# Hybrid decoder layer on 8 cores: the samples' keys and values rewritten as bf16 in memory ahead of the attention

**Trace summary.** The page is one execution under the profiler, slowest core; times in us unless marked ns, Lnnn a source line. Parts: engine busy times, 40 slices in busy tenths (PEclk is TensorE's granted clock), DMA queues, the critical chain, the costliest instruction groups (busy, mean ns, idle before and its releaser), DMA issues.

```text
span 2214.9 us, 36467 instructions; the slowest of 8 cores (2196.8 to 2214.9 us)
## 1 busy us (share of the span) xinstructions
PE 1897.6 (86%) x12844; PEld 1157.6 (52%) x12844; DVE 1074.8 (49%) x2312; ACT 617.4 (28%) x1347; POOL 338.2 (15%) x366
## 2 busy tenths in 40 slices
PE   6998423799979987779958997999999999999992
PEld 2454212466655654446635664666666666666661
DVE  6944988522283045443675445344343334333368
ACT  2122432421143144331343330230131132033134
POOL 2014610013310011113310000000000000001331
PEclk9999666799999986669979999999999999999996
DMA  9612100687786479996213344343442433444504
GB/s 167 103 41 48 39 1 11 178 156 128 130 149 127 77 123 171 167 171 110 39 20 61 69 72 66 57 79 50 84 78 50 73 69 68 86 76 80 108 28 135
DMA packets 57601, 196.16 MB, mean 89 GB/s; under 512 B 6032, under 2 KB 13072, under 8 KB 56784
## 3 DMA queue, kind: packets, MB, share of 16 engines
q0 software_dynamic: 44704, 165.64, 44.9%
q1 hardware_dynamic: 12720, 28.19, 4.0%
HBM read 343.81 MB, written 15.49 MB: 162 GB/s over the span
## 4 chain that ended last, share of the span: by engine, by line
PE 70%; DVE 12%; DMA 9%; issue 5%; ACT 2%; POOL 0%; DVEq 0%; ACTq 0%; POOLq 0%; SPq 0%
PE psb L822 29%; PE psb L696 16%; PE psb L838 7%; PE psb L857 5%; PE psb L521 5%; DMA ws<-kTs 4%; DVE RT L1142 4%; DVE TS L1142 2%; DMA ws<-vs 1%; DMA ws<-w_down 1%; PE psb L715 1%; DMA wx<-vs 1%; PE psb L550 1%; PE psb L551 1%; PE psb L745 1%
## 5 line engine op out<-in xcount | busy, mean ns | idle before, releaser
L822 PE MATMUL psb<-AT,ws 128*128 128x364 bf16 (+1 forms) x4080 | 638.8, 318 | 9.1 <-ACT GE L1100 9.1
L822 PEld LDWEIGHTS psb<-AT,ws 128*128 128x128 bf16 x4080 | 398.2, 98 | 249.0 <-issue 11.3
L1142 DVE TENSOR_TENSOR RT<-RT,psb 128x364 f32<-128x364 f32 (+1 forms) x288 | 138.7, 529 | 218.3 <-PE psb L838 116.8
L838 PE MATMUL psb<-ACTG,ws 128*128 128x364 bf16 (+1 forms) x1344 | 215.2, 320 | 18.3 <-DVE RT L1142 10.8
L838 PEld LDWEIGHTS psb<-ACTG,ws 128*128 128x128 bf16 x1344 | 131.4, 98 | 101.5 <-issue 24.3
L696 PE MATMUL psb<-AT,ws 128*128 128x364 bf16 (+1 forms) x1056 | 167.8, 321 | 1.3 <-ACT AT L1086 0.8
L1543 DVE CAST UE<-psb 128x364 bf16<-128x364 f32 x88 | 43.1, 531 | 250.4 <-PE psb L822 250.4
L1523 DVE SCALAR_TENSOR_TENSOR CA<-GE,CW,CA 128x128 f32<-128x128 f32 (+3 forms) x264 | 135.9, 570 | 52.5 <-ACT CA L1120 47.9
L1611 POOL TENSOR_TENSOR LNT<-LNT,RT 128x728 f32<-128x728 f32 (+2 forms) x70 | 124.0, 1771 | 193.7 <-DVE RT L1142 153.7
L696 PEld LDWEIGHTS psb<-AT,ws 128*128 128x128 bf16 x1056 | 103.7, 98 | 65.1 <-issue 3.8
L1006 ACT ACTIVATE LNT<-RT 128x728 f32<-128x728 f32 (+2 forms) x80 | 60.1, 751 | 275.2 <-DVE LNT L1142 215.7
(11 more groups left out here) (252 smaller groups left out, 2582.9 us busy)
## 6 DMA issues: line engine op xcount, KB each, us to landing
ws<-w_gate POOLq DMA_DIRECT2D x22, 1024.0 KB, 8.4
ws<-w_up POOLq DMA_DIRECT2D x22, 1024.0 KB, 8.8
ws<-w_down POOLq DMA_DIRECT2D x32, 512.0 KB, 6.7
ws<-kTs POOLq DMA_DIRECT2D x10, 1024.0 KB, 28.3
ws<-vs POOLq DMA_DIRECT2D x10, 1024.0 KB, 25.9
RT<-xr SPq DMA_DIRECT2D x4, 2180.0 KB, 21.6
ws<-w_out POOLq DMA_DIRECT2D x8, 1024.0 KB, 11.7
ws<-w_k POOLq DMA_DIRECT2D x8, 1024.0 KB, 13.9
```

The costliest lines, as they stand in the source:

```text
L822: ins = pe.matmul(out=bank(t)[:, 0:c1 - c0], lhsT=W[:, kc, (f % 2) * 128:(f % 2) * 128 + 128], rhs=AT[:, kc, c0:c1], start=(kc == 0), stop ...
L838: ins = pe.matmul(out=bank(t)[:, 0:c1 - c0], lhsT=W[:, fl, (mo % 2) * 128:(mo % 2) * 128 + 128], rhs=ACTG[gi % 2][:, fl, c0:c1], start=(fl ...
L1142: tt = lambda out, a, b, op: dve.tensor_tensor(out=out, in0=a, in1=b, op=op)
```

**Timings so far.**

| | before |
|---|---|
| time, median of 2 | 2220.03 us (2219.04 to 2221.01) |
| profiled execution: time, span of its slowest core | 2216.44 us, 2214.9 us |
| spans of the 8 cores | 2196.8 to 2214.9 us |
| busy: PE, DVE, ACT, POOL | 86%, 49%, 28%, 15% |
| granted TensorE clock, by core | 0.911 to 0.920 |
| DMA moved | 196.16 MB, mean 89 GB/s |
| memory read, written | 343.81 MB, 15.49 MB |
| chain that ended last | PE 70%, DVE 12%, DMA 9%, issue 5% |
| kTs loads and vs loads into ws | 1,024.0 KB each, 28.3 and 25.9 us from issue to landing |

**Task.**

```python
def cross_attn(h, k, v, w_q, w_o):
    nb, t, _ = h.shape
    q = (h @ w_q).reshape(nb, t, N_XHEADS, XHEAD_DIM)
    s = jnp.einsum('bthd,bmhd->bhtm', q, k).astype(jnp.float32) * (XHEAD_DIM ** -0.5)
    p = jax.nn.softmax(s, axis=-1).astype(v.dtype)
    o = jnp.einsum('bhtm,bmhd->bthd', p, v).reshape(nb, t, N_XHEADS * XHEAD_DIM)
    return o @ w_o

def layer(x, mk, mv, ...):
    u = x @ w_in
    a_out, new_pool = pool_mixer(u[..., :D_POOL], ...)     # causal means over 2, 4, 8, 16 steps, then a product
    b_out, new_re, new_im = ssm_mixer(u[..., D_POOL:], ...)  # diagonal complex scan, gelu, gate
    mix = jnp.concatenate([a_out, b_out], axis=-1) @ w_out
    h = layer_norm(ALPHA * x + mix, ln1_g, ln1_b)
    h = layer_norm(ALPHA * h + cross_attn(h, mk, mv, w_q, w_o), ln2_g, ln2_b)
    f, new_conv = conv_ffn(h, conv_buf, w_gate, w_up, conv_w, conv_b, w_down)
    return layer_norm(ALPHA * h + f, ln3_g, ln3_b), ...
```

**Change tried.** Two tensors of bf16 in memory, kTb and vb, are added. During the input projection and the mixers GpSimd issues 32 transfers from memory to memory that turn kTs and vs into them: 6 after the first two loads of w_in_p, one in each of 8 rounds of the pooling mixer, one in every fourth round of 32 of the D4 loop, 10 behind that loop. The attention's 32 loads then read kTb and vb, after one wait for all 32 transfers.

```diff
--- before.py
+++ after.py
@@ -157,6 +157,9 @@
     w_o = din("w_o", [8, 128, KC, 256])
     kTs = din("kTs", [16, 128, KC, NMEM])
     vs = din("vs", [16, 128, 2, D])
+
+    kTb = nc.dram_tensor("kTb", [16, 128, KC, NMEM], BF16, kind="Internal").ap()
+    vb = nc.dram_tensor("vb", [16, 128, 2, D], BF16, kind="Internal").ap()
     w_gate = din("w_gate", [22, 128, KC, 256])
     w_up = din("w_up", [22, 128, KC, 256])
     w_down = din("w_down", [NGRP, 8, 128, 8, 256])
@@ -1612,6 +1615,14 @@
         def x_load(out, src, name):
             pool.dma_start(out=out, in_=src, max_dma_last_dim=8192).then_inc(*sig.dma(name, 0))
 
+        def kv_cast(n):
+
+            for k in range(kv_done[0], kv_done[0] + n):
+                out, src = ((kTb, kTs), (vb, vs))[k % 2]
+                pool.dma_start(out=out[k // 2], in_=src[k // 2], max_dma_last_dim=8192).then_inc(*sig.dma("kv_cast", k))
+            kv_done[0] += n
+
+        kv_done = [0]
 
         x_load(XPRE[0], xp[0], "xp0")
         for k4 in range(4):
@@ -1643,6 +1654,7 @@
         pool.dma_start(out=XSH, in_=xsh, max_dma_last_dim=8192).then_inc(*sig.dma("xsh", 0))
         load(("ip", 0), w_in_p[0])
         load(("ip", 1), w_in_p[1])
+        kv_cast(6)
         pool.wait_ge(*sig.at("table_step", "last_y"))
         pool.memset(UT[:, :, 0, 128:K1], 0.0).then_inc(*sig.up("ut_zero", 0))
         pool.memset(UT[0:64, :, 1, 128:K1], 0.0).then_inc(*sig.up("ut_zero", 1))
@@ -1665,6 +1677,7 @@
         for m in range(8):
             if 2 < m + 2 < 8:
                 load(("ip", m + 2), w_in_p[m + 2])
+            kv_cast(1)
             if m in POOL_M:
                 pool.wait_ge(*sig.at("e_zero", 2))
                 pool.wait_ge(*drained(t_p[m][1]))
@@ -1683,10 +1696,13 @@
                 pool.wait_ge(*full(t_b[(g2 - 4) // 2, 1]))
             tt(D4[g2 % 4], COEF[:, g2, :].unsqueeze(2).to_broadcast([128, 8, 64]),
                I64R.unsqueeze(1).to_broadcast([128, 8, 64]), ALU.mult).then_inc(*sig.up("d4", g2))
+            if g2 % 4 == 2:
+                kv_cast(1)
             if g2 == 6:
                 pool.wait_ge(*sig.at("pt_done", 7))
                 pool.wait_ge(*sig.at("es_rolled", 7))
                 pool.dma_start(out=WPL, in_=w_pool.rearrange("b p k n -> p b k n")).then_inc(*sig.dma("wpl", 0))
+        kv_cast(10)
 
         pool.wait_ge(*full(t_wp[7][2]))
         pool.wait_ge(*sig.at("h0_step", "start"))
@@ -1735,9 +1751,10 @@
             load(*order[k])
         for b in range(8):
             load(("q", b), w_q[b])
+        pool.wait_ge(*sig.total("kv_cast"))
         for q in range(16):
-            load(("sk", q), kTs[q])
-            load(("sv", q), vs[q])
+            load(("sk", q), kTb[q])
+            load(("sv", q), vb[q])
         for b in range(8):
             load(("wo", b), w_o[b])
         for mo in range(16):
```

**Predicted.** The prediction took the attention to be bound by transfers, with the softmax, transpose and product loop setting the pace after the change. Minus 47 us for the attention plus 10 us for the casts gave 2183 us, likely range 2158 to 2222.

**Outcome.** Slower: a run takes 1.2% more time than it did.

| | before | after |
|---|---|---|
| time, median | 2220.03 us | 2244.55 us |
| ratio, with 95% interval | | 1.0115 (1.010 to 1.013) |
| profiled span | 2214.9 us | 2240.4 us |
| w_out issued (mixers nearly done) | 430.5 us | 505.0 us |
| attention, from the end of the query products to the first product with w_o | 792.2 to 988.5 us, 196.3 | 868.2 to 1014.1 us, 145.9 |

What follows compares the result with a forecast made beforehand.

Steps and rivals of the forecast that it cites:

- the idle transfer time of the mixers: Mixers: DMA share low, 0.14 from 240 to 280 us, so 32 casts fit there, ending near 350 to 400 us.
- some microseconds: Mixers: how late tiles of w_in_p come when small loads meet the casts.
- the price of a cast: Mixers: each of 32 casts takes at least 6.2 us, so 200 us and more of transfers.
- Right: the attention: Attention: 40 to 55 us shorter, because each of its 32 loads reads half as much.
- the side that reads is the limit: Attention loads: reading limits transfers, so 3.3 us a tile, 106 us for 32, no longer the bound.
- The loop of three items: Attention: softmax, transposes and products set the pace; 4.0 us a turn, 1.4 to 1.55 us an item taken.
- Half right: h0: Mixers: the load of h0, 5.66 us on the chain at 244.71, may double or triple.
- the 5 to 15 us charged for everything: Mixers: total charge for late small loads and GpSimd's time on issues; entered as plus 10 us.
- GpSimd's own time for the issues: D4 loop: GpSimd also spends time on each issue; no separate size given.
- The way to the other side: Mixers: casts of 12 us or more pass 450 us, weights 50 us late; 2270 us; slower by over 2%: 0.07.

**Why the prediction was wrong: the gain came, the price was put at 10 us and was 75.**

- **Main cause.** The casts share GpSimd's queue with the weight loads of the mixers, and the weights wait behind them. TensorE waited 65.7 us for w_in_p, where before it waited for none, and by that the load of h0 began 59.8 us late (304.47 instead of 244.71 us; the rest was absorbed, 5.6 us of it in a wait for VectorE that fell away). The load of h0, on another queue but on the same DMA engines, took 18.83 us instead of 5.66. With that the mixers ended 74.5 us late. The attention won back 50.4 us (196.3 to 145.9), which leaves the loss of 25 us.
- **The step that failed: when the first casts are issued.** The forecast took the idle transfer time of the mixers as free for all 32 casts and charged "some microseconds" for w_in_p. It did not follow the program order on GpSimd: the first six casts stand behind the second w_in_p load, and that load waits until 145.5 us for a product, before the change and after it. So the six went out at 146 us, in front of the third w_in_p load, and TensorE waited 48.6 us for that load. With those six alone moved ahead of the waiting load, all 32 kept, the kernel took 2207.5 us, 0.5% faster than before the change instead of 1.15% slower, so their place cost 37 us. The mixers were then still 40 us late (w_out, the first weights of the next stage, issued at 470.3 us instead of 430.5): 23.8 us of waits for w_in_p, 11.6 us more for h0 and 4.9 us for w_glu.
- **The second step that failed: the price of a cast.** The forecast said at least 6.2 us and, with an end near 350 to 400 us, counted on little more. From 390 to 410 us, with nearly nothing else under way, the engines wrote 112 GB/s at a share of 0.99: 1.049 MB at that rate are 9.4 us, half as much again, and the last cast landed at 488 us, not at 350 to 400. What this size alone cost was not isolated. The loads of w_in_p (163 to 251 us) and of h0 (304 us) lay ahead of 350 us, so casts of 6.2 us would have stood there too, for a shorter time each. The loads of w_glu, issued at 473 us, took 22.3 and 39.9 us to land instead of 15.5 at most, yet TensorE did not wait for them with the whole change; it did for 10.3 us in the run of the casts alone.
- **Right: the attention.** A gain of 40 to 55 us was forecast, 50.4 measured. With bf16 loads and only two casts the kernel took 2166.7 us beside 2219.8, ratio 0.977 (0.975 to 0.979). That the side that reads is the limit holds as far as it was used: loads without change of type ran at 238 to 251 GB/s at a share of 0.7 (by estimate about 350 GB/s if the share were 1). The loop of three items set the pace: 4.03 us a turn where it ran free, as in the kernel before, and 4.24 us as the mean of the attention. The forecast allowed 1.4 to 1.55 us an item because of a granted clock of 0.70. That 0.70 (810 to 840 us of the kernel before) mixed two parts: 1.00 from 808 to 816 us, where the turn of 4.03 us lies, and 0.59 from 820 to 849 us, where loads held the items up. With the loads out of the way the clock was 0.94 and 1.00 between 885 and 945 us. The 1.46 us an item that came of it (145.9 us for 100) lie in the forecast's range, but its reason did not hold for most of the attention; that part was luck.
- **Half right: h0.** It was to double or triple and took 3.3 times as long (5.66 to 18.83 us). With 13.2 us it alone filled the 5 to 15 us charged for everything, and the sum lacked the larger item. GpSimd's own time for the issues, which the forecast also named, was about 0.6 us each, and TensorE waited 3.8 us for the D4 blocks, where before it waited 10.6.
- **The way to the other side was named, by another road.** The forecast had weights late because casts run past 450 us into the stage of w_out. In the run the last cast landed at 488 us, and w_out was itself only issued at 505 us, so no cast stood ahead of it; the delay had come earlier, at w_in_p.
- **Volume or place.** The casts alone, with the attention's loads left in float32, took 2291.0 us in one run, 71 us more than before. With 22 casts for 11 samples, six of them ahead of the load that waits and 16 behind the load of w_pool, the kernel took 2178.5 us, ratio 0.982 (0.979 to 0.984), with 4.9 us of waits for w_in_p, mixers 12 us late and an attention of 145.7 us. So place is shown as the cause for the 37 us of the first six. For the 28 us between 40 and 12 us late, the casts were both moved and fewer, and the shares of the two stay open.

The Trainium skill, "DMA: Bandwidth & Descriptors", section "Two DMAs through the same engine are not ordered", says that within one queue of one DMA engine descriptors start in order. The trace agrees: the w_in_p load issued at 163.35 us, behind six casts issued from 146.06 us, landed 54.3 us later, after the last of the six, and its product began at 218.15 us. The same page of the Trainium skill, section "Queues, rings and completion order", says that an engine takes turns between its queues packet by packet. The trace agrees: the load of h0, issued at 304.47 us on the other queue, landed at 323.3 us, ahead of a cast that had been issued at 295.38 us and took 35.9 us, but needed 3.3 times its time of before.

**What to carry to other kernels.**

Idle transfer time is usable only at a place in the queue: before filling it, list in program order what stands in front of the new transfer on its issuing engine (a load that waits holds it back) and what stands behind it (that load now waits for it). Put bulk ahead of the instruction that waits (37 us here), or behind the last small load of a stage, and keep its volume to what the gap holds at the price measured for that kind of transfer; the rest can stay where it was, as ten float32 tiles did here at no cost to the attention.

**What the runs showed of the hardware that was not expected.**

- A cast from memory to memory wrote 112 GB/s at a full share, one from memory to the chip 168 GB/s. Counted as memory traffic, both are about 336 GB/s a core (224 read and 112 written, or 336 read), with 8 cores at work. The Trainium skill, "HBM Reference", section "Specifications (TRN2)", gives about 358 GB/s of memory a core; both stand below that. That memory traffic is the limit fits these two numbers, and no run isolated it.
- In the loop of the attention a turn of three items took 4.03 us at a granted clock of 1.00 (the upper level, 2.4 GHz), in the kernel before (808 to 816 us) and after (888 to 892 us). From 1000 to 1010 us after, at a granted clock of 0.50 (the lower level, 1.2 GHz), the turns took 4.4 to 4.6 us. Half the clock thus went with a loop slower by a seventh at most; that the clock alone made these last turns slower is not shown.
